# A sparse attention layer on eight cores: key loop reordered, a masked zero tile ahead of the keys, one index product moved to GpSimd

**Profile.** One profiled execution on the slowest core, in us unless ns is written; L12 is line 12 of the kernel. 1 busy time (PEld: TensorE's weight loads), 2 busy tenths in 40 slices (PEclk: granted clock), 3 DMA queues, 4 the chain that ended last, 5 costly groups with the idle time before them and its releaser, 6 DMA issues.

```text
span 1747.2 us, 36678 instructions; the slowest of 8 cores (1738.5 to 1747.2 us)
## 1 busy us (share of the span) xinstructions
PE 1276.2 (73%) x11174; PEld 646.9 (37%) x11320; DVE 1211.3 (69%) x1895; ACT 1127.7 (65%) x1458; POOL 718.2 (41%) x823
## 2 busy tenths in 40 slices
PE   3555566576677778878787878787887778878786
PEld 2333333353333333333343333343433334334342
DVE  4455555532778778888888879797888978879600
ACT  3334334335556667777768677877878688788674
POOL 3345553347776575465252535243151521410201
PEclk9888888878788789899989999898999999989898
DMA  7433334331000110010101010101000000000001
GB/s 205 112 114 126 110 110 129 97 96 45 17 27 28 41 41 15 28 41 2 42 3 40 3 40 3 40 1 41 2 29 14 3 28 2 14 15 2 26 2 37
DMA packets 37608, 77.16 MB, mean 44 GB/s; under 512 B 6832, under 2 KB 16048, under 8 KB 37168
## 3 DMA queue, kind: packets, MB, share of 16 engines
q1 hardware_dynamic: 37424, 74.82, 13.4%
HBM read 66.41 MB, written 8.39 MB: 43 GB/s over the span
## 4 chain that ended last, share of the span: by engine, by line
PE 43%; DVE 19%; ACT 18%; issue 15%; DMA 2%; DVEq 1%; POOL 1%; ACTq 1%; SPq 0%; POOLq 0%
PE p_pp L596 22%; PE p_ff L596 11%; ACT s_ET L870 10%; PE p_oo L596 7%; DVE s_junk L1250 4%; DVE s_SC L1080 4%; PE p_ff L599 3%; DVE s_kbufa L1072 2%; ACT s_junk L870 2%; ACT s_xna L870 2%; DMA s_wst<-wK 1%; DMA s_wst<-w 1%; ACT L870 1%; DVE s_SC L1072 1%; DVE s_KT L1133 1%
## 5 line engine op out<-in xcount | busy, mean ns | idle before, releaser
L870 ACT ACTIVATE s_ET<-p_pp 128x1024 bf16<-128x1024 f32 x658 | 663.3, 1025 | 137.3 <-PE p_oo L596 132.9
L1250 DVE TENSOR_SCALAR_CACHE_REDUCE s_junk<-s_SC,s_thr 128x512 uint8<-128x512 f32 (+14 forms) x165 | 429.7, 2604 | 19.2 <-DVE s_thr L1080 0.5
L596 PEld LDWEIGHTS p_oo<-s_Vaug,s_ET 128*128 128x128 bf16 x5072 | 232.3, 101 | 178.5 <-issue 108.0
L596 PE MATMUL p_oo<-s_Vaug,s_ET 128*128 128x65 bf16 x5072 | 275.9, 200 | 8.4 <-ACT s_OcmpA L870 6.4
L1080 DVE SCALAR_TENSOR_TENSOR s_SC<-s_junk,s_wi,s_SC 128x512 f32<-128x512 bf16 (+1 forms) x213 | 185.3, 870 | 69.5 <-ACT s_junk L870 52.0
L596 PE MATMUL p_pp<-s_QnT,s_KT 64*128 64x512 bf16 x724 | 149.3, 406 | 84.7 <-ACT s_ET L870 81.6
L870 ACT ACTIVATE s_junk<-p_ff 128x1024 bf16<-128x1024 f32 (+1 forms) x142 | 139.3, 981 | 62.6 <-DVE s_SC L1080 31.5
L596 PE MATMUL p_pp<-s_QdT,s_KT 64*128 64x512 bf16 x544 | 115.7, 415 | 81.2 <-ACT s_ET L870 61.1
L596 PE MATMUL p_pp<-s_i,s_negd 128*128 128x512 bf16 x482 | 164.8, 416 | 11.0 <-issue 10.1
L1382 POOL TENSOR_TENSOR s_ktmp2b<-s_kqi,s_csb 128x128 f32<-128x128 f32 x15 | 6.8, 454 | 364.6 <-ACT s_wi L870 362.6
L596 PE MATMUL p_ff<-s_wQb,s_hTb 128*128 128x512 bf16 (+1 forms) x596 | 147.7, 381 | 10.3 <-ACT s_hTb L870 6.0
(11 more groups left out here) (177 smaller groups left out, 2229.3 us busy)
## 6 DMA issues: line engine op xcount, KB each, us to landing
s_xta<-x_all SPq DMA_DIRECT2D x32, 512.0 KB, 4.8
s_wst<-wQ SPq DMA_DIRECT2D x32, 291.5 KB, 3.4
s_wst<-w SPq DMA_DIRECT2D x32, 256.0 KB, 4.0
s_xt<-x_own SPq DMA_DIRECT2D x16, 512.0 KB, 3.3
s_xr<-x_own SPq DMA_DIRECT2D x16, 512.0 KB, 3.4
y<-s_xr SPq DMA_DIRECT2D x16, 512.0 KB, 2.7
s_wst<-wO SPq DMA_DIRECT2D x16, 256.0 KB, 3.0
s_csa<-cs_all SPq DMA_DIRECT2D x32, 64.0 KB, 2.4
```

The lines of the kernel that those rows point to most:

```text
L596: return e.matmul(out, lhsT=lhsT, rhs=rhs, start=start, stop=stop, skip_group_check=True)
L870: return e.activation(out=out, in_=in_, func=func, **kw)
L1250: e.tensor_scalar(out=junk8[:, 0:n], in0=SC[:, 0:n], scalar1=thr[:, 0:1], scalar2=None, op0=ALU.is_ge, op1=ALU.add, accum_out=thr[:, 1:2]) ...
```

**Starting point.**

| | before |
|---|---|
| median time, 3 runs | 1751.24 us (1749.53 to 1758.26) |
| the profiled execution's own time | 1748.72 us |
| its span, slowest core | 1747.2 us |
| spans of the 8 cores | 1738.5 to 1747.2 us |
| PE busy | 1276.2 us, 73% |
| DVE busy | 1211.3 us, 69% |
| ACT busy | 1127.7 us, 65% |
| POOL busy | 718.2 us, 41% |
| 0 to 420 us: PE, DVE, ACT, POOL busy | 240.85, 197.09, 159.61, 184.79 us |
| 1400 to 1600 us: PE, DVE, ACT, POOL busy | 159.04, 160.33, 161.64, 45.57 us |

**Computes.**

```python
h = rms_norm(x, norm_gain)
proj = jnp.einsum('bsd,dc->bsc', h, w_in)        # queries, keys, values, gates, index queries and keys
...
# window branch: diff = query position - key position, WINDOW = 512
mask = (diff >= 0) & (diff < WINDOW) & (kpos[None, :] >= 0)
...
# indexer: 4 heads, then the 256 best keys of each query
logits = jnp.einsum('bthd,bsd->bths', qi_b, ki) * (IDX_DIM ** -0.5)
score = jnp.einsum('bths,bth->bts', jax.nn.relu(logits), wi_b).astype(jnp.float32)
score = jnp.where(key_pos[None, None, :] <= t[None, :, None], score, NEG)
_, idx = lax.top_k(score, topk)
...
o_nsa = g[..., 0:1] * o_cmp + g[..., 1:2] * o_sel + g[..., 2:3] * o_win
...
return x + jnp.einsum('bsc,cd->bsd', mixed, w_out)
```

**Modification.**

- The window branch of block i reads key tiles 2i-3 to 2i+1 in place of 2i-4 to 2i+1. For that the cores of parity 0 get 128 rows of zeros ahead of their sequence (and tables, masks and positions shifted by one tile), so that on both parities the last key tile, 2i+1, is the diagonal one; the tile of zeros is masked on parity 0.
- In the key loop DVE copies KT ahead of key_norm and scales x behind it; POOL swaps the halves ahead of its two casts; SP loads x first. The last key transposes move into the opening, and only the last column of hidT is cleared, by DVE.
- The first index head's weighted product, formerly DVE's, is done by POOL, which interleaves it with the parts of its mixing; the causal mask of SC is added in two operations of 128 columns.
- The root of the mean square of the own rows moves from two ACT operations to two of POOL.

```diff
-    add_call("win", i, [kt for kt in range(2 * i - 4, 2 * i + 2) if kt >= 0])
+    add_call("win", i, [kt for kt in range(2 * i - 3, 2 * i + 2) if kt >= 0])
...
-OPENING = [("bias", 0, 0, 0), ("hid", 0, 0, 0), ("key", 0, 0, 0)]
+OPENING = [("bias", 0, 0, 0), ("key", NT - 2, 0, 0), ("hid", 0, 0, 0), ("key", NT - 1, 0, 0)]
...
+def sums_read(m):
+
+    return 3 * (m // 2) + (3 if m % 2 else 1)
...
             for t in range(NT):
+                if t + 3 < NT:
+                    load_x(t + 3)
+                if t >= 1:
+                    stage_in(N_WK + 2 * t)
                 if t >= 1 and t + 1 < NT:
                     load_cs(t + 1)
-                stage_in(N_WK + 2 * t)
+                if t == 0:
+                    stage_in(N_WK)
                 stage_in(N_WK + 2 * t + 1)
-                if t + 3 < NT:
-                    load_x(t + 3)
...
-            for n in range(N_LOOP + 3, N_ALL - 4):
+            for n in range(N_LOOP + 3, N_LOOP + 8):
                 stage_in(n)
             load_x2(1)
-            for n in range(N_ALL - 4, N_ALL):
+            for n in range(N_LOOP + 8, N_ALL):
...
-            key_transpose(NT - 2)
...
-                    k = kt - (2 * i - 4)
-                    if k not in (2, 3):
-                        masks = [[(winneg[:, k if k < 2 else k - 2, :], i4[:])]] * 2
+                    if kt == 0:
+                        masks = [[(mab[:, 0:128], i4[:])] for _ in range(2)]
+                    if kt in (2 * i - 3, 2 * i + 1):
+                        masks = [m + [(winneg[:, kt == 2 * i + 1, :], i4[:])] for m in masks]
...
-                        if kt >= 2 * i:
-                            masks[g].append((mab[:, (kt - 2 * i) * 128:(kt - 2 * i + 1) * 128], i4[:]))
+                        if kt == 0:
+                            masks[g].append((mab[:, 0:128], i4[:]))
+                        if kt == 2 * i + 1:
+                            masks[g].append((mab[:, 128:256], i4[:]))
...
-                act(xn_b[:], xt[:], AF.Square, accum_out=st_b[:, 0:1]).then_inc(a_x2, n_x2.tick())
-                e.wait_ge(a_x2, n_x2.n)
-                act(st_b[:, 1:2], st_b[:, 0:1], AF.Ln, scale=1.0 / 1024.0, bias=epsb[:, 0:1]).then_inc(a_x2, n_x2.tick())
-                e.wait_ge(a_x2, n_x2.n)
-                act(st_b[:, 2:3], st_b[:, 1:2], AF.Exp, scale=-0.5).then_inc(a_rms2, 1)
+                act(xn_b[:], xt[:], AF.Square, accum_out=st_b[:, 0:1]).then_inc(a_x2, 1)
...
-                        e.wait_ge(v_R, 2 * (m - 1))
+                        e.wait_ge(v_R, sums_read(m - 2))
...
-                        e.wait_ge(p_kT, NT - 1)
                         projections_done(e)
-                        e.wait_ge(p_kT, NT)
-                        e.wait_ge(g_c1, 3)
+                        e.wait_ge(v_hid, 1)
                     read_hidden(j, w)
                 elif kind == "cmpo":
+                    e.wait_ge(p_kT, NT)
...
                 key_squares(t)
+                if t >= 3:
+                    copy_KT(t - 3)
+                key_norm(t)
                 if t + 2 < NT:
                     rms(t + 2)
-                key_norm(t)
-                if t >= 3:
-                    copy_KT(t - 3)
                 key_rotated(t)
...
             copy_KT(NT - 3)
-            copy_KT(NT - 2)
+            e.wait_ge(g_k2, NT)
+            e.wait_ge(a_kstd, NT)
+            e.memset(hidT[:, :, :, 255:256], 0.0).then_inc(v_hid, 1)
             e.wait_ge(d_c1, 80)
             compression_bias(0)
+            copy_KT(NT - 2)
             copy_KT(NT - 1)
...
-                    for h in range(4):
+                    for h in range(1, 4):
                         m = PAIR[j, ch, h // 2]
                         rr = RR[m % 2][:, h % 2, 0:w]
                         e.wait_ge(a_F, READ["idx", j, ch, h // 2])
-                        if h == 0:
-                            ts(scs, rr, wi[j % 2][:, 0:1], None, ALU.mult).then_inc(v_R, 1)
+                        if h == 1:
+                            e.wait_ge(g_S, PAIR[j, ch, 0] // 2 + 1)
                         else:
-                            e.wait_ge(v_R, 2 * m + h % 2)
-                            stt(scs, rr, wi[j % 2][:, h:h + 1], scs, ALU.mult, ALU.add).then_inc(v_R, 1)
-                e.wait_ge(v_R, 2 * (PAIR[j, nchunks(j) - 1, 1] + 1))
-                tt(SC[:, n - 256:n], SC[:, n - 256:n], mab[:], ALU.add).then_inc(v_S, 1)
+                            e.wait_ge(v_R, 3 * (m // 2) + h - 1)
+                        stt(scs, rr, wi[j % 2][:, h:h + 1], scs, ALU.mult, ALU.add).then_inc(v_R, 1)
+                e.wait_ge(v_R, sums_read(PAIR[j, nchunks(j) - 1, 1]))
+                tt(SC[:, 0:128], SC[:, 0:128], mab[:, 0:128], ALU.add).then_inc(v_S, 1)
+                tt(SC[:, n - 128:n], SC[:, n - 128:n], mab[:, 128:256], ALU.add).then_inc(v_S, 1)
...
-                cast(N_WK + 2 * t)
-                cast(N_WK + 2 * t + 1)
                 e.wait_ge(v_kbn, t + 1)
                 e.wait_ge(d_cs[t % 2], 16 * (t // 2 + 1))
                 if t >= 1:
                     e.wait_ge(v_kr, t)
                 swap_halves(kbuf[t % 2], ktmp2_a, cs_a[t % 2], 8).then_inc(g_k2, 1)
+                cast(N_WK + 2 * t)
+                cast(N_WK + 2 * t + 1)
             projections_done(e)
-            e.wait_ge(p_kT, NT)
-            e.memset(hidT[:], 0.0).then_inc(g_c1, 1)
...
-                e.wait_ge(a_rms2, j + 1)
+                e.wait_ge(a_x2, j + 1)
                 e.wait_ge(d_x2, 16 * (j + 1))
+                ordered(e.tensor_scalar(out=st_b[:, 1:2], in0=st_b[:, 0:1], scalar1=1.0 / 1024.0, scalar2=EPS, op0=ALU.mult, op1=ALU.add))
+                ordered(tt(st_b[:, 2:3], st_b[:, 1:2], mhalf[:, 0:1], ALU.pow))
                 e.tensor_scalar(out=xn_b[:], in0=xt[:], scalar1=st_b[:, 2:3], scalar2=None, op0=ALU.mult).then_inc(g_xn, 1)
...
+            def first_head(j, ch):
+
+                w = min(512, nkeys(j) - ch * 512)
+                m = PAIR[j, ch, 0]
+                e.wait_ge(v_nsel, 2 * j)
+                e.wait_ge(a_F, READ["idx", j, ch, 0])
+                e.tensor_scalar(out=SC[:, ch * 512:ch * 512 + w], in0=RR[m % 2][:, 0, 0:w], scalar1=wi[j % 2][:, 0:1], scalar2=None,
+                                op0=ALU.mult).then_inc(g_S, 1)
+
...
             for i in range(NQ):
-                if i >= 1:
-                    mix_global(i - 1)
-                mix_local(i)
+                chunks = nchunks(i + 1) if i + 1 < NQ else 0
+                for k in range(8):
+                    if k < chunks:
+                        first_head(i + 1, k)
+                    if k < 5:
+                        if i >= 1:
+                            mix_global(i - 1, k)
+                    else:
+                        mix_local(i, k - 5)
...
-    A = (s <= 128 * p + q)
-    B = (128 + s <= 128 * p + q)
-    mab = np.concatenate([np.where(A, 0.0, -1e30), np.where(B, 0.0, -1e30)], axis=1).astype(np.float32)
+    mab = np.concatenate([np.full((128, 128), 0.0 if p else -1e30), np.where(s <= q, 0.0, -1e30)], axis=1).astype(np.float32)
...
-        diff = 128 * (p + 4 - j) + q - s
+    win = np.zeros((128, 2, 128), np.float32)
+    for n, back in enumerate((4, 0)):
+        diff = 128 * back + q - s
...
+    c["cs_all"] = cs_table(np.maximum(np.arange(S_LEN) - 128 * (1 - p), 0))
...
-        m["x_all"] = np.ascontiguousarray(x[b])
+        m["x_all"] = np.ascontiguousarray(x[b] if p else np.concatenate([np.zeros((128, 1024), np.float32), x[b][:S_LEN - 128]]))
```

More of the change, by code:

```diff
@@ L199, in build @@
     e4_d = din("e4", [128, 16, 128], BF16)
-    win_d = din("winneg", [128, 4, 128], BF16)
+    win_d = din("winneg", [128, 2, 128], BF16)
     cmpneg_d = din("cmpneg", [NQ * 128, 256], BF16)
@@ L221, in build @@
         mab = sbuf(es, "mab", [128, 256], BF16)
-        winneg = sbuf(es, "winneg", [128, 4, 128], BF16)
+        winneg = sbuf(es, "winneg", [128, 2, 128], BF16)
         gq = sbuf(es, "gq", [128, 2, 128])
@@ L299, in build @@
         with ExitStack() as es3:
-            hidT = sbuf(es3, "hidT", [128, 2, 2, 256], BF16)
             kc = sbuf(es3, "kc", [128, 2, 2, 64])
@@ L303, in build @@
             kct2 = sbuf(es3, "kct2", [128, 2, 2, 64])
+            hidT = sbuf(es3, "hidT", [128, 2, 2, 256], BF16)
         with ExitStack() as es2:
@@ L380, in build @@
         a_x2 = sem("a_x2")
-        a_rms2 = sem("a_rms2")
         a_exp = sem("a_exp")
@@ L403, in build @@
         g_cast = sem("g_cast")
+        v_hid = sem("v_hid")
         g_k2 = sem("g_k2")
@@ L417, in build @@
         v_S = sem("v_S")
+        g_S = sem("g_S")
         g_half = sem("g_half")
@@ L842, in _ @@
                 elif kind == "key":
-                    key_transpose(NT - 1)
+                    key_transpose(j)
                 elif kind == "cmpo":
@@ L953, in read_compressed_keys @@
                 act(KcT[:].rearrange("p (a b) -> p a b", b=128), KcP[:], AF.Copy).then_inc(a_KcT, 1)
-            n_x2 = Count()
             def x_front(j):
```

(71 more changed lines are left out.)

**Effect.** New time over old: 1.0052, so slower.

The changed kernel takes 1764.28 us (median of 14 runs, 1760.89 to 1771.89), the kernel before 1755.95 us in the runs beside it. The ratio is 1.0052 (95% interval 1.0028 to 1.0077): slower by about 9 us, where 43 us less had been forecast.

What follows compares the result with a forecast made beforehand. PE and ACT were taken to bound the attention steps together, DVE not. Terms of 20 + 17 + 5 + 3 + 4 summed to 49 us; as coupled savings rarely all arrive, 43 us below 1751 was forecast: 1708 us, range 1686 to 1728.

Steps and rivals of the forecast that it cites:

- the product on GpSimd: First index head's product moved from DVE: takes 40.7 us off DVE, but DVE isn't the bound; zero net.
- the key loop: KT copy and key transpose leave the chain, scaling of x shortens: 0.5 to 0.9 us a tile, about 20 us.
- the window: Attention steps: fourteen window steps vanish, 17 us; a masked tile fewer in each block gives some 5 us.
- strongest way to slower: GpSimd's product late in 71 chunks, ACT held, key loop gains nothing: about 1765 us; slower by over 0.5% 0.03.
- PE and ACT bound the time together: Attention steps: PE needs 0.93 us for scores with mask and 0.26 us for value products, about 1.2 us a step.
- The opening: Before the blocks: shorter waits for the first hidden read and the load of x, 4 us.
- The small ACT operations: In each block ScalarE loses two small operations: 3 us.

**Why the prediction was wrong.**

The forecast was 1708 us, 43 us below the kernel before; the kernel took 1764.28 us, 0.52% (9 us) over the kernel before. Two terms failed in their mechanism: the product on GpSimd, put at nothing, cost 25.5 us when it was moved alone (13 to 22 us by the runs that took it back), and the key loop, put at 20 us, lost 5. A third, the window, was twice too large, which is another 11 us. That the kernel got slower, and not just less fast, comes from the product.

**The main cause of the loss: the first index head's product on GpSimd was counted as free.** The prediction gave it zero net, since "DVE isn't the bound". With this product on GpSimd alone (interleaved with GpSimd's mixing, all else as before), the kernel took 1777.61 against 1752.08 us: 25.5 us slower. Taking it back in the changed kernel was worth less, 13 us. It isn't a matter of load. With a product of the same size computed on GpSimd for nothing, and DVE doing its own, the changed kernel took 1736.95 us, about 22 us less than the changed kernel by the ratios. It is the latency in a closed loop: ACT may write the next read-out of a pair of heads only once DVE has summed from the buffer, DVE may sum only once GpSimd has written the product, and GpSimd needs the read-out. The chain of waits of the changed kernel, core 4, shows one turn of it (start us, us, what):

```profile
715.69 1.46 DVE s_SC L1088
...
717.23 1.03 ACT s_junk L885
...
718.43 1.86 POOL s_SC L1475
...
720.38 1.46 DVE s_SC L1088
```

A turn is 4.69 us (720.38 - 715.69), of which 1.86 us is GpSimd's product. In the same block of the kernel before DVE did that product in 0.48 to 1.33 us and came round every 4.2 us on the mean of three turns (704.09 to 716.73); with the idle product on GpSimd beside it, every 4.1 us (709.28 to 721.57). The move took 46 us of products off DVE. Against that its other sums grew by 38 us, and its idle time ahead of this work from 83 to 124 us, of which 103.4 us is now the wait for GpSimd. The share of DVE and GpSimd on the chain that ended last rose from 19% and 1% to 24% and 9%.

The prediction had this course as its strongest way to slower (the product late, ACT held, the key loop gaining nothing), at about 1765 us, and gave everything slower by over 0.5% a chance of 0.03. The path was right there, and its weight wrong. That 1765 us is so near the measured 1764.28 us is partly luck: it stood for 14 us over a kernel before of 1751 us and the measured loss is 9 us, and the larger wait was DVE's own, while ACT's for the sums of DVE rose only from 31.5 to 43.1 us.

**That "PE and ACT bound the time together" held for late blocks only.** In the kernel before DVE hardly waited for PE between 569 and 772 us:

```profile
DVE s_xr L1072 <- PE p_ff L596: 9.9, 5, 3.2
```

9.9 us in 203: there, by this reading, DVE's chain (select, sums, 11 passes, mask; DVE was busy for 167.5 of these 203 us) is the bound, and a product that arrives later lengthens the block directly. In this stretch the blocks grew by about 3 us each. The busy shares of about 80% on three engines hid this; DVE's wait for the output products was 125.9 us in all, but 105.1 of them lie behind 1093 us, 54.9 us in one piece.

**The key loop: the mechanism was named rightly, the term was not.** The prediction saw that the scaled x would hang behind the key normalization and that the cycle through DVE would stay, and still counted 0.5 to 0.9 us a tile, 20 us. The chain through DVE did get shorter, by 0.4 us (6.75 to 6.36 us on the mean), though not by a faster scaling: the prediction took 1.20 us from one slow tile and expected 0.75 us, which was already the median before, and the scaling then took 0.95 us. The rest of the tile, PE's transposes and products up to the next read-out, ran at a mean granted clock of 0.58 in place of 0.65 and grew from 3.46 to 3.88 us. A tile took 10.2 us as before. Besides, the loop lost 7 us at its start: the kernel before ran its first three tiles, which have no KT copy to wait for, in 7.3 us each, and the late scaling made them 10.4 us. With the old order put back the kernel took the same time (1.0063 times the kernel before, where the changed kernel took 1.0052 times). With the scaling of x moved ahead of the key normalization again and all else as changed (the KT copy early, GpSimd's casts behind the swap, the load of x first), a tile took 7.66 us and the kernel 1686.95 us, 75 us less than the changed kernel by the ratios. That is what the change could have gained in this loop: the copy's move frees PE's key transpose (how much of the 75 us the new order of casts and loads gives was not separated), and the scaling's move ties the next transposes to the same DVE chain again.

**The window: right in kind, half in size.** 14 steps and the mask products of one tile in each block were sized at 22 us. Alone they brought 0.62%, 11 us. ACT had 13.4 us less to do and waited 6.5 us more. Up to the mask of block 9 nothing was gained (992.6 us in both kernels); this fits blocks that DVE bounds, in which the removed steps are off the path.

**The opening: right in size.** The hidden read and the loads were counted at 4 us; with the key loop's old order in place the mask of block 0 came at 398.0 in place of 402.8 us.

**The small ACT operations** (counted at 3 us; the root of the mean square moved to GpSimd) were not measured by themselves, but there is a sign that this part cost time. With the product back on DVE the whole rest of the change brought 0.23% (1747.58 us), where the zero tile and the shorter window alone brought 0.62% (1739.58 us). Both write the mask of block 0 at the same time (402.8 and 403.4 us, means of the cores), but that of block 15 at 1634.1 and 1623.1 us, in one profiled execution each. In the blocks these two kernels differ in the root on GpSimd and in the waits between the parts of its mixing; which of the two costs stays open. PE's longer wait for the x that GpSimd scales (22.3 us in the changed kernel, 6.2 us before) is something else: it comes with the products that GpSimd does first (21.5 us with the product moved alone), and the run with the idle product had it too (24.8 us) and was fast.

So the parts don't simply add up. By the runs with one part alone, 25.5 us for the product, 11 us back for the window, 5 for the opening and 5 lost in the key loop give 14 us; measured were 9 us. Taken out of the changed kernel the product is worth 13 us, and then the rest gains 4 us where it should gain 11. GpSimd's interleaved order, which the run with the idle product suggests is favourable in the late blocks, and the root on GpSimd, which seems to cost, are both in that difference, and their sizes stay open.

**What to carry to other kernels.**

Moving an operation off a busy engine pays only if its result isn't awaited in a loop: here a product of 0.5 to 0.7 us on DVE became 1.7 us on GpSimd between two engines that wait for each other, and 46 us of relief cost 25 us of time. When an operation is moved behind another, ask what waited for the one that now comes later: the rest of the reordered key loop, with the early KT copy, could have given about 75 us, and the later scaling of x took all of it. Look in the trace for tiles that lack one of the waits: the first tiles of the old loop, without the KT copy, showed a period of 7.3 us before anything was changed. One tile is not a reading: here the granted clock and a 1.20 us scaling both differed from their neighbours. An average of 80% on three engines says nothing of which one bounds a given block; the wait for the other engine, stretch by stretch, does.

**What the runs showed of the hardware.**

The same product, 128x512 from bf16 to f32 with one scalar per partition, took 663 ns on the mean on DVE (median 486 ns) and 1729 ns on the mean on GpSimd, 2.6 times as long. The Trainium skill, "GPSIMD Engine Reference", section 4.1, calls one-input operations on GpSimd roughly line-rate; the measurement here differs, and it decides. Section 8 of the same page of the Trainium skill says that GpSimd shares its SBUF interfaces with VectorE, with contention for DVE instructions of two SBUF inputs, as these sums are; the trace agrees in that DVE's sums went from 870 to 1047 ns on the mean once GpSimd had products beside them. That this contention cost little by itself (the kernel with the idle product was the faster one) was not expected.
